# Second block's differential attention: GpSimd scales the second softmax, and VectorE joins the two softmaxes after the next unit's maxima

### What is the reference?

```python
def _diff_attend(q, k, v, lam):
    q1, q2 = jnp.split(q, 2, axis=-1)
    k1, k2 = jnp.split(k, 2, axis=-1)
    s1 = jnp.einsum('bhqd,bhkd->bhqk', q1, k1).astype(jnp.float32) * DA_SCALE
    s2 = jnp.einsum('bhqd,bhkd->bhqk', q2, k2).astype(jnp.float32) * DA_SCALE
    w = jax.nn.softmax(s1, axis=-1) - lam * jax.nn.softmax(s2, axis=-1)
    return jnp.einsum('bhqk,bhkd->bhqd', w.astype(v.dtype), v)
```

### Which lines change?

VectorE no longer multiplies the second softmax. After the reciprocal it signals `sums_inverted`, and goes on to the next maxima. GpSimd waits for `sums_inverted`, does the same multiplication in place, and signals `second_scaled`. VectorE waits for that in the new function `joined(s)`, which stands behind `max2(s + 2)`, and there scales the first softmax, adds the second and signals `p_ready`. For units 16 to 31 nothing moves. The lists of TensorE, ScalarE and SP are the same.

```diff
+            for u in range(16):
+                pool_e.wait_ge(sums_inverted, u + 1)
+                s0 = 4 * (u % 3) + 2
+                nc.gpsimd.tensor_scalar(prob[u % 3][:, 1, :], prob[u % 3][:, 1, :], small[:, s0 + 1:s0 + 2],
+                                        small[:, 14:15], ALU.mult, ALU.mult).then_inc(second_scaled, 1)
...
                 dve.wait_ge(exp_ready, 8 + u + 1)
-                ch.link(vv.reciprocal(small[:, s0:s0 + two], small[:, s0:s0 + two]))
+                inverse = vv.reciprocal(small[:, s0:s0 + two], small[:, s0:s0 + two])
                 w = prob[u % 3]
                 if two == 2:
-                    ch.tick(vv.tensor_scalar(w[:, 1, :], w[:, 1, :], small[:, s0 + 1:s0 + 2], small[:, 14:15],
-                                             ALU.mult, ALU.mult))
-                    ch.sync()
+                    inverse.then_inc(sums_inverted, 1)
+                else:
+                    ch.link(inverse)
+                    vv.tensor_scalar(w[:, 0, :], w[:, 0, :], small[:, s0:s0 + 1], None, ALU.mult)\
+                        .then_inc(p_ready, 1)
+
+            def joined(u):
+                s0, w = 4 * (u % 3) + 2, prob[u % 3]
+                if u < 16:
+                    dve.wait_ge(second_scaled, u + 1)
                     vv.scalar_tensor_tensor(w[:, 0, :], w[:, 0, :], small[:, s0:s0 + 1], w[:, 1, :],
                                             ALU.mult, ALU.add).then_inc(p_ready, 1)
-                else:
-                    vv.tensor_scalar(w[:, 0, :], w[:, 0, :], small[:, s0:s0 + 1], None, ALU.mult)\
-                        .then_inc(p_ready, 1)
...
                 prob2(s)
                 if s + 2 < 32:
                     max2(s + 2)
+                joined(s)
```

More of the change, by code:

```diff
@@ L444, in build_program @@
         lam_exp = sem("lam_exp")
+        sums_inverted = sem("sums_inverted")
+        second_scaled = sem("second_scaled")
         sub_sq = sem("sub_sq")
```

### What did one profiled run look like?

The page is one execution under the profiler, slowest core; times in us unless marked ns, Lnnn a source line. Parts: engine busy times, 40 slices in busy tenths (PEclk is TensorE's granted clock), DMA queues, the critical chain, the costliest instruction groups (busy, mean ns, idle before and its releaser), DMA issues.

```text
span 3597.6 us, 70310 instructions
## 1 busy us (share of the span) xinstructions
PE 3491.2 (97%) x27342; PEld 3337.9 (93%) x27342; DVE 2541.8 (71%) x4337; ACT 1731.0 (48%) x3177; POOL 116.1 (3%) x209
## 2 busy tenths in 40 slices
PE   6899999999999999999999999999998999999998
PEld 6898889898899999999999999988966999999998
DVE  7976535888658797878787888943356776767555
ACT  4531113546855454545445445742155655555444
POOL 0001000000100000000000000000000000000000
PEclk9999999999999999999999999999999999999999
DMA  9979876654666868687877777532211455555554
GB/s 404 406 265 366 341 280 221 252 183 152 223 252 237 315 241 313 249 303 250 303 264 298 268 282 295 197 129 88 91 45 37 172 195 193 194 191 195 177 192 161
DMA packets 118196, 829.40 MB, mean 231 GB/s; under 512 B 13104, under 2 KB 13232, under 8 KB 26800
## 3 DMA queue, kind: packets, MB, share of 16 engines
q1 hardware_dynamic: 88416, 619.20, 47.5%
q0 software_dynamic: 29520, 206.58, 15.1%
HBM read 806.86 MB, written 16.78 MB: 229 GB/s over the span
## 4 chain that ended last, share of the span: by engine, by line
PE 88%; DVE 6%; ACT 2%; DMA 2%; issue 1%; POOL 0%; SPq 0%; DVEq 0%; ACTq 0%
PE ps L1182 23%; PE ps L1184 23%; PE ps L1183 23%; PE ps L1157 9%; DVE arena L1749 2%; PE ps L1265 1%; PE ps L1267 1%; PE ps L1268 1%; ACT arena L615 1%; DVE ring_low L1739 1%; DMA gates_scratch<-arena 1%; PE ps L1581 1%; DMA gates_scratch<-cb 1%; PE ps L1209 0%; PE ps L1211 0%
## 5 line engine op out<-in xcount | busy, mean ns | idle before, releaser
L615 ACT ACTIVATE w_parts<-ring 128x512 fp32r<-128x512 f32 x1288 | 791.7, 630 | 909.3 <-PE ps L1184 671.0
L1739 DVE TENSOR_TENSOR ring_low<-ring,w_parts 128x512 fp32r<-128x512 f32 x1288 | 831.6, 687 | 390.4 <-ACT w_parts L615 345.8
L1184 PE MATMUL ps<-x_high,ring_low 128*128 128x256 f32 (+1 forms) x3840 | 1081.2, 282 | 0.0
L1184 PEld LDWEIGHTS ps<-x_high,ring_low 128*128 128x128 f32 x3840 | 720.8, 188 | 7.7
L1182 PE MATMUL ps<-x_high,w_parts 128*128 128x256 f32 (+1 forms) x2464 | 701.8, 285 | 1.7 <-DVE ring_low L1739 1.0
L1183 PE MATMUL ps<-x_low,w_parts 128*128 128x256 f32 (+1 forms) x2464 | 700.6, 284 | 0.0
L1739 DVE TENSOR_TENSOR ring_low<-ring,w_parts_ff 128x512 fp32r<-128x512 f32 (+1 forms) x544 | 356.8, 674 | 197.8 <-ACT w_parts_ff L615 190.2
L1182 PE MATMUL ps<-at_high,w_parts 128*128 128x256 f32 x1792 | 494.6, 276 | 0.0
L1183 PE MATMUL ps<-at_low,w_parts 128*128 128x256 f32 x1792 | 494.6, 276 | 0.0
L1184 PE MATMUL ps<-at_high,ring_low 128*128 128x256 f32 x1792 | 494.6, 276 | 0.0
L615 ACT ACTIVATE w_parts_ff<-ring 128x512 fp32r<-128x512 f32 (+1 forms) x544 | 332.7, 619 | 317.2 <-PE ps L1184 254.5
(11 more groups left out here) (288 smaller groups left out, 6306.4 us busy)
## 6 DMA issues: line engine op xcount, KB each, us to landing
ada<-in_ada POOLq DMA_DIRECT2D x144, 1024.0 KB, 7.1
ring<-in_peer_down SPq DMA_DIRECT2D x128, 1024.0 KB, 4.9
ring<-in_peer_up SPq DMA_DIRECT2D x128, 1024.0 KB, 5.9
ring<-in_w_in SPq DMA_DIRECT2D x102, 1024.0 KB, 6.6
ring<-in_w_up SPq DMA_DIRECT2D x88, 1024.0 KB, 4.8
ring<-in_w_down SPq DMA_DIRECT2D x64, 704.0 KB, 4.0
arena<-in_ada SPq DMA_DIRECT2D x32, 1024.0 KB, 7.8
arena<-in_ada POOLq DMA_DIRECT2D x16, 1024.0 KB, 7.5
```

Source lines behind the costliest of these rows:

```text
L615: return nc.scalar.activation(*a, **k)
L1184: ins = mm(to, w_low, high(k), start=False, stop=(k == k_all - 1))
L1739: vv.tensor_tensor(ring_low[:, slot, cols], ring[:, slot, cols], parts[:, m, 0:w].bitcast(F32), ALU.subtract).then_inc(lo_ready, 1)
```

### How long did it take before?

| | us |
|---|---|
| median of 3 runs | 3599.85 |
| lowest and highest | 3598.56, 3603.22 |
| the profiled execution's own time | 3599.3 |
| its span in the profile | 3597.6 |
| TensorE, busy | 3491.2 (97% of the span) |
| VectorE, busy | 2541.8 (71%) |
| ScalarE, busy | 1731.0 (48%) |
| GpSimd, busy | 116.1 (3%) |
| TensorE's granted clock, mean | 0.991 of full |

### What was predicted before the run?

TensorE (88% of the chain) and, in differential units, a two-unit loop of waits bound it. Fifteen units at 6.29 us, 94.3 against 43.4, plus ends: 3599.3 + 51 = 3650.3 us profiled, median 3651; range 3630 to 3664.

### What happened to the run time?

New time over old: 1.0133, so slower.

The changed kernel takes 3650.4 us (median of 4 runs, 3647.8 to 3653.37) against 3601.12 us before (4 runs, 3598.56 to 3603.22). The ratio is 1.0133, with a 95% interval of 1.0121 to 1.0145: slower by about 49 us. The profiled execution took 3650.33 us.

The account below looks back on a forecast made before the run.

Parts of the forecast that it names:

- The loop: Differential units: join to maxima to next join advances one unit, 4.90 us at full clock, +31.7 us over 15 steps.
- the loop of two units: Kernel before, differential units: chain from maxima to maxima advances two units in 5.58 us, 2.79 us a unit.
- The clock: TensorE in differential units: pauses of 2.27 us make its clock change back and forth; 6.29 us a unit, +50.9 us.
- two thirds of the units cold: Differential units: share expected at TensorE's lower clock, adding 2/3 x 2.08 us to the 4.90 us unit.
- clock always full: Rival for the differential units: one-unit loop with TensorE's clock staying up, +31.9 us, 3631 us; chance 0.14.
- GpSimd: Second softmax's multiplication there: 0.56 to 3.9 us, hidden under TensorE's work and the maxima, so cost taken as nothing.
- The ends: First and last differential units: first join some 0.7 us later, some 0.5 us back at the end; together 0.2 us.
- The 0.5 us at the last: End of the differential units: some 0.5 us returns, since the last transposes had waited for TensorE.
- up to one: Latent units after the differential ones: starting cold adds up to a us.
- The gain that was never there: Differential units: if TensorE could use all VectorE's saved time, 2.79 falls to 2.63 us a unit, saving 2.4 us.

Follow-up runs that it names:

- e1: Kernel before, with only the join moved behind the next maxima, VectorE still multiplying: 3655.15 us against 3603.92 for the kernel before, ratio 1.0149.
- e2: Changed kernel, GpSimd multiplying, but the join back ahead of the next maxima: 3604.35 us against 3603.92 for the kernel before, ratio 1.0003.
- e4: Changed kernel, with TensorE computing scores three units ahead: 3602.27 us against 3603.92 for the kernel before, ratio 0.9998.
- e6: Kernel before, with TensorE computing scores three units ahead, VectorE doing all the softmax: 3602.31 us against 3603.07 for the kernel before, ratio 0.9997.
- e7: Changed kernel, with three more unused multiplications on GpSimd per differential unit: 3652.84 us against 3603.07 for the kernel before, ratio 1.0147.
- e3: Changed kernel, with two unused matmuls in TensorE's pause of units 1 to 15: 3629.82 us against 3603.92 for the kernel before, ratio 1.0076.
- e9: Changed kernel, with two unused matmuls per TensorE pause and four GpSimd multiplications for one: 3634.27 us against 3602.65 for the kernel before, ratio 1.0081.

### Why was the prediction right?

**The loop.** Right. TensorE's list makes the maxima of unit s + 2 wait for the join of s - 1, and putting the join of s behind them leaves one unit per round. Predicted 4.90 us at full clock, measured 4.79: the join adds 0.66 us to the chain and not 0.76, since it starts at 2666.93 us by the timeline, 0.09 us before the record of the scaling ahead of it ends. Before, that overlap was the reciprocal's, which I took out with the multiplication. Predicted 6.98 us at the lower clock, measured 7.02. e1, e2 and e4 show the cause: the place alone gives the loss, GpSimd alone does not, and scores further ahead remove it.

What I read into the kernel before was too much, though it enters no term: not the loop of two units, nor TensorE, has to be what set its pace. VectorE has no pause in that list (its five instructions fill the 2.78 us from join to join), and with the scores early (e6) the joins stay 2.77 us apart. Its own work gives the old pace by itself, and the two-unit loop merely fitted it.

**The clock.** Predicted: changing, two thirds of the units cold, +51 us. It did change, seven falls and eight rises from the second join on, so the mean of 5.97 us a unit lies (5.97 - 4.79) / (7.02 - 4.79) = 0.53 of the way to cold, not 0.67. That term was too large by 15 x (6.29 - 5.97) = 4.8 us. Little of it is the clock: I had taken all 15 steps as equal, and three are not. The first has no values in it (5.31 us from join to join), and in the last two the scores and maxima are those of the latent units (4.90 us each at the upper clock). The twelve between them average 6.21 us, 0.64 of the way to cold, close to my two thirds. That closeness is partly chance: in e1 and e7, which have the same loop, the same twelve lie at 0.59 and 0.73. What made the total right, 51.1 us between the profiles, is 3 us outside the attention and 1.6 us more at the ends than forecast; the 3 us are luck. The medians of the same comparison differ by 49.3 us. The rival "clock always full" would have been the case of e3: right in its loop, wrong in that the clock does not survive a pause of 2.18 us in every unit. The Trainium skill, "TensorE: Matmul & The Clock Gate" under "Why this matters for your kernels", warns only of longer pauses than these. Staying below them was not enough here: the profile shows 0.50 after pauses of 2.18 us again and again.

**GpSimd.** Taken at nothing, and it was nothing: 0.77 us, covered; 3.1 us are covered too (e9). Nor did the two engines slow each other where they worked at once: in e4 GpSimd multiplies beside VectorE's maxima, which took 1221 ns on average as in the kernel before, and its multiplication took 767 ns. The Trainium skill's 769 ns for 512 elements ("GPSIMD Engine Reference", "Elementwise — side-by-side cycle accounting") agrees with the 771 ns of the changed profile's 16 multiplications, although that page gives it for another loop.

**The ends.** Predicted +0.7 us at the first join: from the first maxima to the first join it was 4.34 us (2648.57 - 2644.23) where it had been 3.73 (2649.09 - 2645.36). The 0.5 us at the last came back as well; the latent units then took 60.6 us from the last join to the last maxima, 1.2 more than before, which I had put at up to one.

**The gain that was never there.** Where I had written that TensorE would gain 2.4 us if the loop were not there, the mended kernels show less: over the same edit without GpSimd 0.2 to 0.3 us in the attention's length, 0.4 and 0.7 us in the joins alone. VectorE's freed time went into waiting for ScalarE's exponentials, a wait that I had named in two expectations and not in the prediction. Whether that wait or TensorE's own work, 38.7 us busy of the 40.8 in e4, now sets the pace was not tested.

### What carries over to other kernels?

When an instruction that signals another engine is moved behind one that waits for it, write out the loop through both lists and count **how many units it advances per round**: the work in the loop hardly changed here, but the same loop for one unit in place of two made a unit 1.7 times as long. The idle time that this leaves on TensorE is paid twice, once as waiting and once as a lower clock (29 and 17 us here), and matmuls that nobody needs, put into the pause, win the second part back. Before work is moved to an idle engine, ask which engine is next once the first is relieved; here the relief was worth 0.2 to 0.3 us over 16 units.

### What did the runs show of the hardware?

TensorE's granted clock fell to 0.50 with a pause of 2.18 us in each unit of 4.79 to 7.02 us, seven times, each after the pause, when TensorE was at work again. It stayed at 1.00 with pauses of 1.12 us (e3, 64 us), and it rose again in the middle of the same loop, at the end of a unit's matmuls at 1.2 GHz. I had expected falls, but more whole units at the upper clock: up to the 14th join only two gaps were 4.8 us. On GpSimd the same 128x512 multiplication with two scalars from memory takes 0.77 us and VectorE's 0.55 us; GpSimd started 0.10 us after the end of VectorE's reciprocal, and VectorE's join 0.03 us after GpSimd's end (e2). The first use of GpSimd's arithmetic in the program, 390 us after it had issued its last transfer, was as fast as all later ones (762 to 772 ns).
